# Down weights of the experts on ScalarE's DMA queue instead of SyncE's

**Profile.** The page is one execution under the profiler, slowest core; times in us unless marked ns, Lnnn a source line. Parts: engine busy times, 40 slices in busy tenths (PEclk is TensorE's granted clock), DMA queues, the critical chain, the costliest instruction groups (busy, mean ns, idle before and its releaser), DMA issues.

```text
span 1501.4 us, 15035 instructions
## 1 busy us (share of the span) xinstructions
PE 1409.6 (94%) x6108; PEld 603.5 (40%) x6108; DVE 358.4 (24%) x874; ACT 226.1 (15%) x461; POOL 51.5 (3%) x37
## 2 busy tenths in 40 slices
PE   6999999998999999999999999999999999999997
PEld 5886664444444453333333333333333333333332
DVE  3555672503320122121121111112111111211211
ACT  3113332113320021010010011001001100100101
POOL 0502310000000000000000000000000000000000
PEclk9999999999999999999999999999999999999998
DMA  9433113063228356999999999999999999999992
GB/s 350 159 124 113 56 57 112 1 265 122 70 104 329 147 217 266 433 433 433 431 432 430 433 429 430 432 433 433 431 432 430 432 428 431 432 433 430 430 384 114
DMA packets 22581, 468.52 MB, mean 312 GB/s; under 512 B 4012, under 2 KB 4164, under 8 KB 5364
## 3 DMA queue, kind: packets, MB, share of 16 engines
q1 hardware_dynamic: 22292, 467.21, 74.3%
q10 hardware_dynamic: 256, 0.85, 0.2%
HBM read 467.01 MB, written 1.05 MB: 312 GB/s over the span
## 4 chain that ended last, share of the span: by engine, by line
PE 60%; DMA 31%; DVE 4%; POOL 2%; ACT 2%; issue 1%; SPq 0%; POOLq 0%; DVEq 0%; ACTq 0%
DMA weights<-in_w_gate_up_dram 31%; PE ps L933 20%; PE ps L639 6%; PE ps L528 6%; PE ps L957 5%; PE ps L719 4%; PE ps L727 4%; PE ps L493 2%; PE ps L558 2%; PE ps L832 2%; PE ps L810 2%; PE ps L967 1%; PE ps L567 1%; ACT hnT L1022 1%; POOL arena L478 1%
## 5 line engine op out<-in xcount | busy, mean ns | idle before, releaser
L933 PE MATMUL ps<-weights,hnT 128*64 128x512 f32 x2000 | 440.5, 594 | 21.5 <-DMA weights<-in_w_gate_up_dram 21.5
L933 PEld LDWEIGHTS ps<-weights,hnT 128*64 128x64 f32 x2000 | 139.3, 137 | 318.1 <-issue 277.3
L957 PE MATMUL ps<-weights,hnT 128*64 128x512 f32 x1016 | 227.9, 601 | 7.7 <-ACT hnT L1022 7.7
L1022 ACT ACTIVATE hnT<-ps 128x512 f32<-128x512 f32 (+1 forms) x96 | 50.5, 526 | 807.2 <-PE ps L493 573.6
L1604 DVE TENSOR_SCALAR ssmT<-ps 128x512 f32<-128x512 f32 x32 | 22.1, 692 | 525.8 <-PE ps L933 525.8
L957 PEld LDWEIGHTS ps<-weights,hnT 128*64 128x64 f32 x1016 | 70.8, 138 | 145.3 <-issue 129.0
L639 PE MATMUL ps<-weights,hnT 128*128 128x512 f32 x224 | 98.0, 594 | 1.6 <-issue 1.6
L528 PE MATMUL ps<-hnT,weights 128*128 128x272 f32 x384 | 89.8, 396 | 0.0
L493 PE MATMUL ps<-const,ssmT 128*128 128x128 f32 (+1 forms) x346 | 54.7, 291 | 33.9 <-DVE ssmT L1611 21.1
L528 PEld LDWEIGHTS ps<-hnT,weights 128*128 128x128 f32 x384 | 73.6, 192 | 15.4 <-issue 0.2
L493 PEld LDWEIGHTS ps<-const,ssmT 128*128 128x128 f32 (+1 forms) x346 | 38.2, 146 | 89.5 <-DVE ssmT L1611 49.1
(11 more groups left out here) (203 smaller groups left out, 931.4 us busy)
## 6 DMA issues: line engine op xcount, KB each, us to landing
weights<-in_w_gate_up_dram SPq DMA_DIRECT2D x57, 4096.0 KB, 20.2
weights<-in_w_down_dram SPq DMA_DIRECT2D x30, 4096.0 KB, 20.2
weights<-in_w_blocks_dram SPq DMA_DIRECT2D x29, 2048.0 KB, 7.7
weights<-in_w_gate_up_dram SPq DMA_DIRECT2D x4, 3072.0 KB, 12.6
weights<-in_w_gate_up_dram SPq DMA_DIRECT2D x5, 2048.0 KB, 7.2
arena<-in_w_gate_up_dram SPq DMA_DIRECT2D x5, 1024.0 KB, 12.9
weights<-in_w_down_dram SPq DMA_DIRECT2D x2, 2048.0 KB, 9.1
weights<-in_w_down_dram SPq DMA_DIRECT2D x1, 3072.0 KB, 11.7
```

Source lines behind the costliest of these rows:

```text
L933: mm = pe.matmul(bank(4 + b)[64 * a:64 * a + 64, :], xe[:, 2 * (k % 4) + k // 4, :], w[:, FF * b + 512 * a:FF * b + 512 * a + 512], start= ...
L957: mm = pe.matmul(bank(7)[64 * c:64 * c + 64, :], actT[:, P * j + SLOTS * a:P * j + SLOTS * a + SLOTS], pair[kk % 2][:, 512 * c:512 * c + 5 ...
L1022: return nc.scalar.activation(o, i, ACT.Copy)
```

**Timings so far.**

| what | value |
|---|---|
| median of 3 runs | 1499.85 us (1499.34 to 1502.44) |
| the profiled execution | 1503.17 us |
| its span in the trace | 1501.4 us |
| TensorE busy | 1409.6 us, 94% of the span |
| DMA | 468.52 MB, mean 312 GB/s |
| chain that ended last | TensorE 60%, DMA 31% of the span |
| DMA on queue 1 / queue 10 | 467.21 MB / 0.85 MB |

**Reference program.**

```python
logits = (tok @ w_router + b_router).astype(jnp.float32)
top_v, top_i = lax.top_k(logits, TOP_K)          # TOP_K = 4
...
for e in range(N_EXPERTS):                       # 32
    gu = tok @ w_gate_up[e] + b_gate_up[e]       # 1024 x 2048
    gate, up = gu[:, :EXPERT_FF], gu[:, EXPERT_FF:]
    gate = jnp.minimum(gate, SWIGLU_LIMIT)
    up = jnp.clip(up, -SWIGLU_LIMIT, SWIGLU_LIMIT)
    act = (up + 1.0) * (gate * jax.nn.sigmoid(SWIGLU_ALPHA * gate))
    out = out + dense_w[:, e:e + 1] * (act @ w_down[e] + b_down[e])
```

**Change tried.** The down load is issued by ScalarE, inside its `unit`, between the wait on dn_free that was there already and the copy to y_sb. SyncE's loop over experts keeps the two halves of gate and up and loses the down load with its wait. The bytes, the destinations, the semaphores and the condition for each load stay the same: before, SyncE waited for the same value of dn_free. The first expert's down weights (issued in two parts during the mixer) and those of the overflow loop stay on SyncE's queue. For expert 30 the load is cut to three quarters, as before, because a pair of its chunks is held elsewhere.

```diff
+    def load_down(eng, e, cols=slice(0, 2 * SLOT)):
+
+        dst = weights[:, 4 * SLOT + cols.start:4 * SLOT + cols.stop]
+        eng.dma_start(dst, w_down[bass.ds(e, 1), 0, :, cols].rearrange("e p n -> (e p) n")).then_inc(dn_in[0], 16)
+
...
-            def load_down(e, i, cols=slice(0, 2 * SLOT)):
-
-                dst = weights[:, 4 * SLOT + cols.start:4 * SLOT + cols.stop]
-                sp.dma_start(dst, w_down[bass.ds(e, 1), i, :, cols].rearrange("e p n -> (e p) n")).then_inc(dn_in[i], 16)
-
...
-                for kind, parts, load, freed, counts in (("gu", GU_PARTS, load_gate_up, gu_free, KD), ("dn", DN_PARTS, load_down, dn_free, 4)):
+                for kind, parts, load, freed, counts in (("gu", GU_PARTS, load_gate_up, gu_free, KD),):
...
                     load_expert(jj + EXPERTS, code % EXPERTS)
+                    sp.wait_ge(dn_free, (jj + EXPERTS) * 4)
+                    load_down(sp, code % EXPERTS)
...
                 act_e.wait_ge(dn_free, u * 4 + 4)
+                if ahead:
+                    held_pairs = sum(kind == "dn" for kind, i in HELD.get(u + 1, [])) if isinstance(u, int) else 0
+                    load_down(act_e, u + 1, slice(0, 2 * D * (4 - held_pairs)))
                 copy(y_sb, bank(7)).then_inc(ysb_ok, 1)
```

More of the change, by code:

```diff
@@ L381, in _ @@
                     sp.dma_start(gf_bc, final_g.partition_broadcast(P)).then_inc(late_in, 16)
-                    load_down(0, 0, upper)
+                    load_down(sp, 0, upper)
                     load_held(held_gu[0:3])
@@ L429, in _ @@
             sp.wait_ge(*used_up("WO1"))
-            load_down(0, 0, lower)
+            load_down(sp, 0, lower)
             sp.wait_ge(logit_ps, 2)
```

**After the run.** New time over old: 1.0045, so close to no change.

The changed kernel takes 1509.61 us (median of 20 runs, 1503.15 to 1513.07) beside 1504.04 us for the kernel before (20 runs, 1499.18 to 1507.10): a ratio of 1.0045, 95% interval [1.0034, 1.0056]. By this ratio it is slower by 6.8 us, 5.1 to 8.4, a small change but clear of the noise; the two medians differ by 5.6 us, the two means by 6.0, and the forecast of the difference was 6.0. The forecast of the time itself, 1505.9 us, is 3.7 us too low, because it was added to a median of 3 runs, 1499.85, and the median over 20 runs of the same kernel is 1504.04. A good part of the spread goes with the granted clock of the execution.

What follows compares the result with a forecast made beforehand. TensorE was taken to bound experts 0 to 4 and from 27 on, the DMA stream those between. Sharing 4.1 us plus ScalarE's issues 0.5 and 1.4 made 6.0 us, on 1499.85 giving 1505.9 us; range 1501 to 1513.

Steps and rivals of the forecast that it cites:

- What bounds the kernel: Expert stage: TensorE bounds experts 0 to 4 at 27.91 us each, then DMA at 29.17, TensorE again from expert 27.
- SyncE gains nothing: SyncE's queue: it loses one wait and 0.33 us of issue per expert but is idle around them; gain 0.
- ScalarE's issue: Before the copy to y_sb: adds 0.5 us per looped expert, 0.35 unrolled, to TensorE's cycle; 1.9 us in sum.
- Experts 0 to 25: nowhere: ScalarE's issue costs nothing in these experts: TensorE's cycle becomes 28.41 us, still under 29.17, and only eats the stall.
- The sharing, s = 4.1 us: DMA-bound experts: down data on the second queue delay the second half of gate and up, shifting TensorE once by 4.1 us.
- Nothing else becomes late: DMA-bound experts: down load lands 5.6 us after the half, wanted at 11.3; next first half lands at 15.3, wanted at 21.5.
- the formula for s: DMA-bound experts: 8.2 - s us of the second half is left, delayed by equal down data, so s = 8.2 - s.
- Stalls: TensorE's waits ahead of L933 fall from 1.0 to some 0.5 us; last stalled group starts near 1334, not 1329.77.
- Order of arrival (no sharing): Rival, 15%: engines finish queued gate-and-up rows before down rows; s is 0, only ScalarE's issues remain, 1501.8 us.
- Loss of throughput: Rival, 13%: sharing two queues lowers the DMA rate 4% in 21 periods, 7 us more: 1513 us.
- Serving the newer queue first: Rival, 4%: all 8.2 us left of the second half wait behind the down load: 1510 us, or more.
- A higher rate with two queues: Rival, 8%: engines with two queues overlap the start and end of rows, raising the DMA rate: some 1495 us.

Runs made afterwards that it cites:

- the first experiment: The changed kernel with ScalarE issuing the down load after the copy to y_sb, not before it: 1504.83 us in one run beside 1501.48 for the kernel before.

**Why the prediction was right, point by point.**

*What bounds the kernel.* Three phases, with the period of 29.17 us in the middle set by bytes: confirmed, but for the first phase, which has experts 0 to 5 and not 0 to 4: the 21 stalls are those of experts 6 to 26. The period and the rate were the same after.

*SyncE gains nothing.* Confirmed: the down load is issued 18.6 us after the stalled group starts in both kernels; the time until landing changed, not the issue.

*ScalarE's issue.* Taken at 0.5 us in the loop and 0.35 written out; measured 0.52 and 0.39. Five of them after the last stall gave 2.05 us in B instead of 1.9. Moving the issue behind the copy removed B's part exactly. "Experts 0 to 25: nowhere" was not quite so. The prediction looked at TensorE's cycle against the period, 28.41 against 29.17 us, and not at the first experts, where TensorE is the bound and its pace sets when the next loads are issued. There the DMA stream broke off once, which cost 0.6 us of A (762.63 with the issue ahead of the copy, 762.03 behind it).

*The sharing, s = 4.1 us.* Measured 3.6 in L, and 3.4 in A where the issue costs nothing. The even share was right; its unit is the packet, and three whole ones fit, the lower end of the 3.6 to 4.9 us given. That A grew by 3.97, so close to 4.1, and the whole by 6.0, to the tenth as forecast, is partly luck: sharing took some 0.5 us less than forecast, and the break in the stream, which the sum had at nothing, some 0.6 us more.

*Nothing else becomes late.* True, but one step of the working was wrong: I had the down load land 5.6 us after the half. It lands 8.5 to 9.7 us after it (19.0 to 20.3 us after issue, not some 16), because the next first half, already issued in the other queue, takes turns with it. It is wanted 11.3 us after, so the error had no price. With 2 us less slack it would have been a stall. The sum of the two loads, which the formula for s used, doesn't depend on it. The same slip spoilt one sign that the prediction named: down loads that still land after 20.2 us were to mean that nothing is shared, and here they land after 19.0 to 20.3 us although 3.6 us are. The sign that holds is the first half's landing, 16.1 us instead of 20.2.

*Stalls.* Forecast 0.5 us each and the last stalled group near 1334; measured 0.5 us, 11.5 us in total, and 1337.23, which is 1333.74 without the 3.49 us by which the mixer ended later.

*The rivals.* Order of arrival (no sharing) fell with L. Loss of throughput fell: 431 GB/s with two queues active. Serving the newer queue first fell with the three packets. A higher rate with two queues didn't show: the slices of the bound phase stay at 431 to 433.

**What to carry to other kernels.**

When the DMA engines are busy for a share of 1.00, a second queue adds no bandwidth; it changes the order of arrival, and what gets in ahead of the transfer that is awaited is paid. Where the DMA stream is the bound in every period, such a delay isn't paid each time but once, when the phase ends; look for the last stalled group and compare there. Look at the start of the phase too: while the other engine is still the bound, its delays can let the DMA stream run dry. An issue placed ahead of a copy that another engine waits for costs its whole time; placed behind the copy it cost nothing.

**What the runs showed of the hardware.**

- Two queues with transfers in flight took turns by packet, here one row per turn: 3.6, 2.3 and 1.5 us of rows of 32, 16 and 8 KB got in during the same 8 us.
- Smaller rows cost a little at full load: 8 more rows on an engine per 12.58 MB cost 0.08 us (29.25 us a period), 24 more cost 0.25 us (29.42).
- Cutting a 128-partition load at partition 32 cut the rate of the whole stage from 431 to 326 GB/s on one queue, and 286 or 292 GB/s with the two parts on two queues, though rows and bytes were the same. The Trainium skill (DMA: Bandwidth & Descriptors, section The descriptor swizzle) says that in a 128-partition transfer each engine writes to one port of SBUF; that a cut transfer loses this and the engines collide at ports would fit, but no run here isolates it.
- A DMA issue behind an ACTIVATE starts while that is still running (0.13 us after its start), as in the first experiment.
